# Residual rows of a decoder trunk: added on TensorE and copied back by ScalarE, instead of added by VectorE

## What was changed

TensorE puts the residual rows of a half tile into the banks as the first term of the sum: eight products with 32 columns of the identity, in the shape of the v products. ScalarE then copies the finished sum from the banks to `xs`, at the places in the order where VectorE added. VectorE does neither.

```diff
 # ScalarE
+            def write_back(tile, half):
+                last = tile * PH * SLOTS + (PH - 1) * SLOTS
+                act.wait_ge(v_used, last + (half + 1) * SLOTS // SUM_BANKS)
+                for a in range(half * COL_TILES // SUM_BANKS, (half + 1) * COL_TILES // SUM_BANKS):
+                    tokens = slice(a * COL_TILE, (a + 1) * COL_TILE)
+                    for j in range(COL_TILES):
+                        ins = nc.scalar.activation(xs[tokens, tile % TILES, j * V_COLS:(j + 1) * V_COLS],
+                                                   peer_acc[j * COL_TILE:(j + 1) * COL_TILE,
+                                                            a * V_COLS:(a + 1) * V_COLS], ACT.Copy)
+                ins.then_inc(peer_added, 1)
...
-            interleave(front, lambda c, s: None, lambda c, s: None, weigh, lambda c, s: None)
+            interleave(front, lambda c, s: None, add_up, weigh, lambda c, s: None)
+            write_back(LAYERS * TILES - 1, 1)
 # VectorE
-            def add_bank(tile, half):
...
-                        ins = nc.vector.tensor_tensor(v, v, peer_acc[j * COL_TILE:(j + 1) * COL_TILE,
-                                                                     a * V_COLS:(a + 1) * V_COLS], ALU.add)
-                tell(ins, peer_added, "peer_added")
...
 # TensorE
+            def put_x(tile, half):
+                k, i = divmod(tile, HALF)
+                pe.wait_ge(h2_ready, k * HALF + i + 1)
+                for a in range(half * COL_TILES // SUM_BANKS, (half + 1) * COL_TILES // SUM_BANKS):
+                    for j in range(COL_TILES):
+                        nc.tensor.matmul(
+                            peer_acc[j * COL_TILE:(j + 1) * COL_TILE, a * V_COLS:(a + 1) * V_COLS],
+                            ident[:, a * COL_TILE:(a + 1) * COL_TILE],
+                            xs[:, tile % TILES, j * V_COLS:(j + 1) * V_COLS],
+                            start=(a % 2 == 0), stop=False, skip_group_check=True)
 # TensorE, slot_v
-                if s % (SLOTS // SUM_BANKS) == 0 and head == 0 and tile > 0:
-                    pe.wait_ge(peer_added, (tile - 1) * SUM_BANKS + s * SUM_BANKS // SLOTS + 1)
+                if s % (SLOTS // SUM_BANKS) == 0 and head == 0:
+                    if tile > 0:
+                        pe.wait_ge(peer_added, (tile - 1) * SUM_BANKS + s * SUM_BANKS // SLOTS + 1)
+                    put_x(tile, s * SUM_BANKS // SLOTS)
...
-                        start=(head == 0 and r == 0 and a % 2 == 0),
+                        start=False,
```

More of the change, by code:

```diff
@@ L837, in weigh, with add_up @@
                     nc.scalar.activation(acts[:, c % 2, :], dots[:, c % 2, :], ACT.Gelu).then_inc(act_ready, 1)
-            interleave(front, lambda c, s: None, lambda c, s: None, weigh, lambda c, s: None)
+            def write_back(tile, half):
[8 more added lines that the diff above has]
+                ins.then_inc(peer_added, 1)
+            def add_up(c, s):
+                tile, head = divmod(c, PH)
+                if head == PH - 1 and s == ADD_AT[0]:
+                    write_back(tile, 0)
+                if head == 0 and tile > 0 and s == ADD_AT[1]:
+                    write_back(tile - 1, 1)
+            interleave(front, lambda c, s: None, add_up, weigh, lambda c, s: None)
+            write_back(LAYERS * TILES - 1, 1)
         @block.vector
@@ L1196, in weigh @@
                         place_of[:].unsqueeze(1).to_broadcast(full), ALU.mult), wts_ready, "wts")
[L1198 to L1203, removed]
             def slot_u(c, s):
@@ L1213, in slot_u @@
                     op0=ALU.mult, op1=ALU.mult, accum_out=dots[:, c % 2, s:s + 1]), u_used, "u_used")
-            interleave(front, slot_u, add_up, weigh, index)
-            add_bank(LAYERS * TILES - 1, 1)
+            interleave(front, slot_u, lambda c, s: None, weigh, index)
         @block.tensor
```

## The computation

```python
for l in range(DEPTH):                       # DEPTH = 2
    ...
    x = x + mix @ w_out[l]
    h = rms_norm(x, ffn_norm_w[l])
    x = x + peer(h, peer_w_q[l], peer_sub_keys[l], peer_u[l], peer_v[l])

def peer(h, w_q, sub_keys, u_tab, v_tab):    # 8 heads, 16 experts each, per token
    ...
    u = u_tab[expert]                        # rows of 1024 floats, gathered
    act = gelu(einsum('td,thkd->thk', xb, u))
    w = gate * act
    return einsum('thk,thkd->td', w, v_tab[expert])
```

## Where the time went without the edit

| what | before |
| --- | --- |
| time, median of 3 runs | 3205.74 us (3204.04 to 3210.26) |
| the profiled execution's own time | 3205.82 us |
| its span in the profile | 3204.1 us |
| TensorE matmul busy | 1988.1 us (62%) |
| VectorE busy | 2257.2 us (70%) |
| ScalarE busy | 460.7 us (14%) |
| GpSimd busy | 1963.1 us (61%) |
| moved by DMA | 1209.05 MB, mean 377 GB/s |
| chain that ended last | DMA 30%, PE 21%, DVE 19%, issue 13%, POOL 13%, ACT 2% |

### One profiled run, no edit

How to read it: one execution, slowest core, us unless ns; L and a number is a source line. 1 busy time by engine, 2 the same in 40 slices (tenths; PEclk the granted TensorE clock), 3 DMA queues, 4 the chain that set the end, 5 groups by cost and what they waited for, 6 DMA issues and landing times.

```text
span 3204.1 us, 34740 instructions
## 1 busy us (share of the span) xinstructions
PE 1988.1 (62%) x12208; PEld 901.0 (28%) x12208; DVE 2257.2 (70%) x5235; ACT 460.7 (14%) x780; POOL 1963.1 (61%) x2074
## 2 busy tenths in 40 slices
PE   7854654787865544886775554688775554444444
PEld 3532431333442211333352221233343221101111
DVE  2378488668667888568757878757856888855553
ACT  3211110223210001122110000122210001000000
POOL 0045666554657677656766677655665777777775
PEclk9877765797876655887986665698877665555555
DMA  9398999998999999999999999999899999999998
GB/s 325 106 349 307 403 407 407 339 352 322 364 401 407 397 407 409 387 380 386 366 405 391 392 408 409 387 405 371 321 399 390 409 405 409 409 409 410 409 409 329
DMA packets 362915, 1209.05 MB, mean 377 GB/s; under 512 B 37842, under 2 KB 38388, under 8 KB 362484
## 3 DMA queue, kind: packets, MB, share of 16 engines
q0 software_dynamic: 294912, 1073.87, 85.9%
q1 hardware_dynamic: 67828, 132.95, 11.2%
HBM read 1204.59 MB, written 2.10 MB: 377 GB/s over the span
## 4 chain that ended last, share of the span: by engine, by line
DMA 30%; PE 21%; DVE 19%; issue 13%; POOL 13%; ACT 2%; SPq 1%; DVEq 0%; POOLq 0%; ACTq 0%
DMA u_ring<-in_peer_u,experts 20%; DMA v_ring<-in_peer_v,v_index 9%; PE act_bank L1257 7%; POOL v_ring L638 7%; POOL u_ring L638 7%; DVE u_ring L1211 5%; PE peer_acc L1474 4%; PE dve_banks L1257 2%; PE act_bank L1299 2%; PE act_bank L1342 1%; PE act_bank L1241 1%; PE peer_acc L1257 1%; DVE work L930 1%; DVE work L919 1%; DVE xs L1157 1%
## 5 line engine op out<-in xcount | busy, mean ns | idle before, releaser
L1211 DVE SCALAR_TENSOR_TENSOR u_ring<-u_ring,h_bank 128x1024 f32<-128x1024 f32 x1024 | 1250.3, 1221 | 635.8 <-DMA u_ring<-in_peer_u,experts 604.1
L1474 PE MATMUL peer_acc<-v_ring,v_wts 128*32 128x256 f32 x8192 | 892.8, 535 | 867.9 <-DMA v_ring<-in_peer_v,v_index 825.0
L638 POOL DMA_INDIRECT v_ring<-in_peer_v,v_index x1024 | 980.9, 958 | 625.5 <-PE peer_acc L1474 374.0
L638 POOL DMA_INDIRECT u_ring<-in_peer_u,experts x1024 | 976.7, 954 | 599.0 <-issue 237.5
L1474 PEld LDWEIGHTS peer_acc<-v_ring,v_wts 128*32 128x32 f32 x8192 | 210.3, 129 | 1456.3 <-DMA v_ring<-in_peer_v,v_index 1153.4
L1257 PE MATMUL act_bank<-w_ring,hT 128*128 128x512 f32 x608 | 295.8, 632 | 8.4 <-ACT h L684 4.9
L1299 PE MATMUL act_bank<-hT,w_ring 128*128 128x256 f32 x640 | 175.2, 434 | 4.1 <-ACT work L684 4.1
L1257 PEld LDWEIGHTS act_bank<-w_ring,hT 128*128 128x128 f32 x608 | 115.9, 201 | 157.7 <-issue 157.7
L837 ACT ACTIVATE acts<-dots 128x16 f32<-128x16 f32 x64 | 13.8, 215 | 959.3 <-DVE u_ring L1211 959.2
L1299 PEld LDWEIGHTS act_bank<-hT,w_ring 128*128 128x128 f32 x640 | 137.4, 221 | 46.9 <-issue 25.0
L684 ACT ACTIVATE work<-act_bank 128x512 f32<-128x512 f32 x66 | 39.2, 595 | 595.7 <-PE act_bank L1257 291.8
(11 more groups left out here) (205 smaller groups left out, 1940.3 us busy)
## 6 DMA issues: line engine op xcount, KB each, us to landing
w_ring<-in_w_in SPq DMA_DIRECT2D x25, 2048.0 KB
w_ring<-in_peer_w_q SPq DMA_DIRECT2D x18, 2048.0 KB
w_ring<-in_w_out SPq DMA_DIRECT2D x10, 2048.0 KB
u_ring<-in_peer_u,experts POOLq DMA_INDIRECT x1024
v_ring<-in_peer_v,v_index POOLq DMA_INDIRECT x1024
u_ring<-in_w_in SPq DMA_DIRECT2D x3, 2048.0 KB, 10.2
v_ring<-in_w_in SPq DMA_DIRECT2D x2, 2048.0 KB, 12.4
xs<-in_x SPq DMA_DIRECT2D x4, 512.0 KB, 11.7
```

Of the source, the lines that this page charges most:

```text
L638: pool.indirect_dma_start(ring[:, n % depth, :], None, table, bass.IndirectOffsetOnAxis(ap=rows, axis=0),).then_inc(landed[n % depth], 16)
L1211: tell(nc.vector.scalar_tensor_tensor(out=row, in0=row, scalar=1.0, in1=h_bank[:], op0=ALU.mult, op1=ALU.mult, accum_out=dots[:, c % 2, s: ...
L1474: ins = nc.tensor.matmul(peer_acc[j * COL_TILE:(j + 1) * COL_TILE, a * V_COLS:(a + 1) * V_COLS], v_wts[:, c % 2, s, :], v_ring[:, n % V_RI ...
```

## Measured

About level: a run takes 0.17% more time than it did.

| | before | after |
| --- | --- | --- |
| time, median of 20 runs each | 3205.84 us (3200.02 to 3212.10) | 3211.36 us (3205.72 to 3218.51) |
| ratio, with its 95% interval | | 1.0017 (1.0010 to 1.0024) |
| span of the profiled execution | 3204.1 us | 3205.5 us |
| VectorE busy | 2257.2 us | 2204.3 us |
| ScalarE busy | 460.7 us | 508.8 us |

The kernel became slower by 5.5 us, small but clear of its interval. Single executions of one kernel lie 12 to 13 us apart, so the two spans are not compared here; stretches of the traces are.

What follows compares the result with a forecast made beforehand. Gathers were taken to bound the kernel where the additions stand. Plus 2 to 3 us at the start, minus 0.5 at the end, minus 1 or 2 near 605 us gave no measurable change: 3206 us, range 3200 to 3212.

Steps and rivals of the forecast that it cites:

- The step that failed: ScalarE's 128 copies start four slots after their sum is done, before the next gelu and next tile's sum; nothing charged.
- A freer VectorE buys nothing: At all but the first of 16 groups of additions, saturated gathers make the 53.4 us taken from VectorE worth nothing.
- The 1 or 2 us that the sum gave it at the first boundary: Near 605 us, where DMA is at 308 GB/s, a freer VectorE was credited with minus 1 or 2 us.
- The identity products: 16 groups of eight products on TensorE, 17 us in all, mostly in idle time; 2 to 3 us charged at the start.
- A copy takes 0.4 us, eight take 3.2: On ScalarE, a copy of 256 columns takes between 0.30 and 0.6 us, taken as 0.4; eight are 3.2 us.
- Half a microsecond won at the end: After the last product, VectorE's 3.44 us become 2.4 to 4.8 us of ScalarE: nothing, or perhaps half a microsecond won.
- The strongest way to the slower side: At most fronts' boundaries TensorE waits out ScalarE's 3.2 us write-back; some six stalls give about 3225 us. Slower: chance 0.12.

## Review

### Why the prediction came out as it did

The forecast was no change that can be measured, 3206 us within 3200 to 3212. The time was 3211.36 us: inside the range and inside 0.2%, but 5.4 us above the forecast, and the interval of the ratio (1.0010 to 1.0024) excludes no change at all. That the range held it, with 0.6 us to spare, is in part luck: the sum had put at nothing the copies that caused the loss.

**The main cause.** In these traces ScalarE works through its queue in order. At two of the boundaries between tiles the eight copies of a half tile, a write-back of 3.07 us, stood ahead of the next gelu and of the exponentials right behind it, and these exponentials empty TensorE's only bank for the front's products. TensorE's wait for that bank rose from 2.58 to 5.55 us at each (once 4.85 in a second profile of the changed kernel), the next v gather waited 2.97 us longer, and twice 2.97 is 5.9 us, against 5.5 measured. The agreement is not exact: of the first delay the two traces of the changed kernel had made up more than half before the second came. With just these two write-backs moved four slots later, and nothing else, the kernel took 3204.87 us, against 3205.59 us of the kernel before and 3211.67 us of the changed kernel beside it.

**The step that failed** was that ScalarE's copies cost nothing, since they start four slots after their sum is done and the next gelu and the next tile's sum come later still. At these two boundaries the gelu was due at once: near 1410 us it ran right behind the write-back, at 1412.46 us where it had run at 1409.83, and the exponentials stood right behind the gelu. The step looked at what the copies need and at who needs them, not at what waits behind them in the same queue. ScalarE is busy 14% of the whole span, but it had no gap at that place.

- *A freer VectorE buys nothing, as the gathers bound the kernel where the additions stand:* that it buys nothing held. It was busy 52.9 us less and waited 41.9 us longer for u rows. With the copies on VectorE instead, which made it as busy as before, the kernel took 3205.11 us; with ScalarE's copies at harmless places it took 3204.87 us. The relief is worth nothing that can be seen. The 1 or 2 us that the sum gave it at the first boundary do not show either: the first gather of the next tile came 0.30 us earlier after the change, and 0.72 with the copies on VectorE. But the reason did not hold at the two places of the loss: near 1400 us the prediction read 401 GB/s, in a window that ended at 1410 us, and in the 10 us behind it the gathers moved 276 GB/s even before the change, against a mean of 377. There TensorE stood for ScalarE, and a delay of ScalarE could reach the gathers.
- The Trainium skill, in "Perfetto Trace Analysis", section "Optimizing Scalar/DVE Operations", says that offloading work to ScalarE may make sense if VectorE is saturated. VectorE was not: 604.1 us of its idle time were waits for u rows before the change, and the trace agrees that the offload brought nothing.
- *The identity products, which start each sum with the residual rows, cost 17 us of TensorE's time, and 2 to 3 us of the whole:* the first number was too small. The trace has two records for each product of this shape (8192 records for the v products of 1024 slots, four a slot), so eight of them are 16 records, not the 8 that the prediction priced; they took 24.8 us in all. That they hide was right as far as the interval goes: with them in place and the copies on VectorE the ratio to before was 1.0001 (0.9993 to 1.0010), so they cost at most 3.2 us. With every one done twice the kernel took 3215.29 us, 3.6 us above the changed kernel, with intervals that overlap: there may be little room left for more.
- *A copy takes 0.4 us, eight take 3.2:* 374 ns and 3.07 us.
- *Half a microsecond won at the end:* 3.07 us of copies in place of 3.44 us of additions behind the last product, 0.37 us.
- *The strongest way to the slower side* had the right mechanism (ScalarE inside a write-back while TensorE needs its bank, for the whole of it), but six such stalls and 3225 us; there were two. At the other boundaries ScalarE was idle 7 to 33 us ahead of its first-half write-backs, or TensorE was still busy with the front's products behind them. It was named as a risk and priced, but its places were not counted: the timeline of ScalarE before, behind the additions at 1400 and 2150 us, holds the queue that shows it.

The Trainium skill's page "Perfetto Trace Analysis", section "Matmuls", says that independent groups of products should rotate through PSUM banks, so that emptying one overlaps with the next group. The trace agrees as far as it goes: with one bank, 2.97 us of a 3.07 us write-back went into TensorE's wait at each of the two places. No run here rotates the banks.

### What to carry to other kernels

Before work moves to an engine that looks idle, look up each place where it will land in that engine's order, and read what stands behind it there: if that is what empties another engine's only buffer, nearly the whole length of the work can go on that engine's time (here 2.97 of 3.07 us). An engine's share of the span (14% here) says nothing of this; the timeline around the place does. Nor does the mean rate of the gathers say what bounds one stretch. The cure is cheap where there is slack in the order: here four slots later, in a gap of 11 us, the same 3.07 us left no loss that could be measured.

### What the runs showed of the hardware

ScalarE copies 32 by 256 elements from the accumulator banks in 374 ns, VectorE in 420 ns. The copies brought no further table load: 166 loads of 1283 ns in the traces before and after, 50 of them for the gelu. In the rows shown a function starts 0.01 to 0.02 us after its load. One tile's 32 records of identity products took 2.14 us in a window whose granted clock was 0.98 of the higher level (2.4 GHz) and 3.87 us in one at 0.52, close to the lower level (1.2 GHz): 1.8 times as long.
